# Batched context work and an earlier gather in one expert loop, a product-tree scan in the gated linear attention, and three activations moved

## The edit

- gdn_prepare: BETA's sigmoid moves behind the first exponential; SZ's silu moves to the end of ACT's part of gdn_scan.
- hgrn_projections: `project` gets `act_after`, which lets ACT do something behind a given job: the silu of the queries behind job 6, the gates of tiles 0 and 1 behind job 22. The silu of SG moves to the start of hgrn_scan, and the stage hgrn_silu is gone.
- hgrn_scan: decays are no longer grown in place. DVE makes a tree of products of neighbouring decays (`next_products`), and multiplies queries QB and keys KS in place with their sibling's product (`grown`); GpSimd does one product per latent tile. PE's turn of tile n - 1 stands in tile n behind levels 0 and 1, and the outputs of its two directions behind levels 2 and 3. On ACT `turned_keys` of tile n - 1 stands behind the gates of tile n + 1.
- experts0: `gate_up_both` and `down_both` do two steps for the latent rows, then two for the context rows. Three more places in the arena hold weights (9 in all). GpSimd fetches the rows of pair i + 2 between the two scatter-adds of pair i. PE's 8 pairs are all written out.
- experts1 (latent only) keeps its order.

The diff's core (indentation cut by 12; many lines are left out):

```
     nc.scalar.activation(TB, TB, ACT.Exp, scale=-1.0).then_inc(dc_g, 1)
+    nc.scalar.activation(BETA, AB[:, :, 8:16], ACT.Sigmoid).then_inc(cum["sum_exps"], 1)
...
+    nc.scalar.wait_ge(cum["sum_exps"], 2)
...
     for i in range(8, 12):
         token_out(i)
-    nc.scalar.activation(BETA, AB[:, :, 8:16], ACT.Sigmoid).then_inc(cum["sum_exps"], 1)
-    nc.scalar.activation(SZ, SZ, ACT.Silu)
...
+    nc.scalar.activation(SZ, SZ, ACT.Silu)
...
-def act():
...
+def queries_ready():
     nc.scalar.activation(HQ, HQ, ACT.Silu)
-    nc.scalar.activation(SG, SG, ACT.Silu)
-phase("hgrn_silu", act=act)
+def first_gates():
+    for n in range(2):
+        hgrn_gates(n)
+project("hgrn_projections", jobs, act_after={n_q + 2: queries_ready, n_q + n_z + 2: first_gates})
...
+for d in range(2):
+    z, ks = hg_decays(n, d), HKS[n % 2][d]
+    if n > 1:
...
+    ac(nc.scalar.activation(ks, z, ACT.Sigmoid, scale=-1.0))
+    ac(nc.scalar.activation(z, z, ACT.Sigmoid))
+    ac.settle()
...
+    for n in range(NT):
+        for l in range(2 if is_lat(n) else 0):
+            for d in range(2):
+                level(n, l, d)
+        if n:
+            for d in range(2):
+                turn(n - 1, d)
+        if n and not is_lat(n):
+            for d in range(2):
+                outputs(n - 1, d)
+        for l in range(2, NL if is_lat(n) else 0):
+            for d in range(2):
+                level(n, l, d)
+            if l < 4:
+                outputs(n - 1, l - 2)
+    for d in range(2):
+        turn(NT - 1, d)
+    for d in range(2):
+        outputs(NT - 1, d)
+def act():
+    nc.scalar.activation(SG, SG, ACT.Silu)
+    for n in range(NT):
...
+        if 1 < n + 1 < NT:
+            hgrn_gates(n + 1)
         for d in range(2):
...
+            if n and not is_lat(n):
+                turned_keys(n - 1, d)
         if is_lat(n):
             for d in range(2):
+                turned_keys(n - 1, d)
+            for d in range(2):
...
+    for d in range(2):
+        turned_keys(NT - 1, d)
+def turned_keys(n, d):
+    nc.scalar.wait_ge(hg["turn"], per_tile(n, d))
+    if n:
+        nc.scalar.wait_ge(hg["out"], per_tile(n - 1, d))
+    nc.scalar.activation(KRT[d], heads(bk(d, 3)[:, :]), ACT.Copy).then_inc(hg["turncopy"], 1)
...
+    for n in range(CT, NT):
         for d in range(2):
...
+    def next_products(n, d, j):
+        dv(nc.vector.tensor_tensor(products(n, d, j + 1), siblings(n, d, j, 0), siblings(n, d, j, 1), ALU.mult))
+    def grown(x, n, d, j, side, other):
+        v = split(x, j)[:, :, :, side, :]
+        by = siblings(n, d, j, other)
+        nb = P >> (j + 1)
+        by = by.rearrange("p h (b a) -> p h b a", a=1).to_broadcast([P, H, nb, 1 << j])
+        return nc.vector.tensor_tensor(v, v, by, ALU.mult)
+    def states(n, d):
...
+        for d in range(2):
+            nc.vector.wait_ge(hg["sig"], per_tile(n, d))
+        if not is_lat(n):
+            for j in range(LEVELS):
+                dv.settle()
+                for d in range(2):
+                    ins = grown(KS[n % 2][d], n, d, j, KSIDE[d], QSIDE[d])
+                    if j < LEVELS - 1:
+                        dv(ins)
+                    else:
+                        ins.then_inc(hg["fin"], 1)
+                    next_products(n, d, j)
+            if n:
+                for d in range(2):
+                    states(n - 1, d)
+            continue
+        for j in range(LEVELS):
             dv.settle()
             for d in range(2):
+                next_products(n, d, j)
+        dv.settle()
+        for d in range(2):
+            merge(n, 0, d)
+        for l in range(1, NL):
+            j = l - 1
+            for d in range(2):
+                nc.vector.wait_ge(hg["att_used"], at_level(n, l, d))
+                ins = grown(QB[n % 2][d], n, d, j, QSIDE[d], KSIDE[d])
+                if l == NL - 1:
+                    ins.then_inc(hg["qfin"], 1)
+                else:
+                    dv(ins)
+                ins = grown(KS[n % 2][d], n, d, j, KSIDE[d], QSIDE[d])
+                ins.then_inc(hg["fin" if l == NL - 1 else "cr"], 1)
...
+    m, r = divmod(q, held)
+    if r < RING:
...
 def stream_in_order(sp):
     for q, (e, r) in enumerate(order):
+        if q >= held:
...
+            sp.wait_ge(*released[first + q - RING])
         w, c = (("moe_w_gate", "moe_w_up")[r % 2], r // 2) if r < 8 else ("moe_w_down", r - 8)
         rows = t[w][l][e].rearrange("(k p) n -> p k n", p=P)[:, 2 * c:2 * c + 2, :]
...
+    def gate_up_both(i, e):
+        xl, xc = XE[:, :, e * M:e * M + CAP_L], XE[:, :, e * M + CAP_L:(e + 1) * M]
+        for jj in (0, 2):
+            wg, wu = {}, {}
+            for j in (jj, jj + 1):
+                wg[j] = held_chunk(2 * i + e, 2 * j)
+                if j == 0:
+                    nc.tensor.wait_ge(ex["silu"], at("silu", i, nh * e + 1))
+                for kk in range(2):
+                    k = 2 * j + kk
+                    for hf in range(2):
+                        mm = nc.tensor.matmul(G_[half(hf), :], xl[:, k, :], wg[j](kk, hf), start=k == 0, stop=k == KB - 1)
+                if j == 3:
+                    mm.then_inc(ex["glat"], 1)
+                wu[j] = held_chunk(2 * i + e, 2 * j + 1)
+                if j == 0:
+                    nc.tensor.wait_ge(ex["hid"], at("hid", i, nh * e + 1))
+                for kk in range(2):
+                    k = 2 * j + kk
+                    for hf in range(2):
+                        mm = nc.tensor.matmul(U_[half(hf), :], xl[:, k, :], wu[j](kk, hf), start=k == 0, stop=k == KB - 1)
+            for j in (jj, jj + 1):
+                for kk in range(2):
+                    k = 2 * j + kk
+                    for hf in range(2):
+                        mm = nc.tensor.matmul(C_[quarter(hf), :], xc[:, k, :], wg[j](kk, hf), start=k == 0, stop=k == KB - 1)
+                    if kk == 1:
+                        mm.then_inc(ex["gate"], 1)
+                    for hf in range(2):
+                        mm = nc.tensor.matmul(C_[quarter(2 + hf), :], xc[:, k, :], wu[j](kk, hf), start=k == 0, stop=k == KB - 1)
...
+        nc.tensor.wait_ge(ex["ht"], at("ht", i, nh * e + 1 + 1))
+        nc.tensor.wait_ge(ex["dl"], at("dl", i, e + 1))
+        for jj in (0, 2):
+            w = {}
+            for j in (jj, jj + 1):
+                w[j] = held_chunk(2 * i + e, 8 + j)
+                for kk in range(2):
+                    f = 2 * j + kk
+                    if gathers:
+                        gather(i + 1, f)
+                    for hf in range(2):
+                        nc.tensor.matmul(D_[half(hf), :], HT[:, f % 4, half(f // 4)], w[j](kk, hf), start=f == 0, stop=f == KB - 1)
+            if jj == 0:
+                nc.tensor.wait_ge(ex["ht"], at("ht", i, nh * e + 2 + 1))
+                nc.tensor.wait_ge(ex["dc"], at("dc", i, e + 1))
+            for j in (jj, jj + 1):
+                for kk in range(2):
+                    f = 2 * j + kk
+                    for hf in range(2):
+                        mm = nc.tensor.matmul(DC_[quarter(2 * kk + hf), :], HTC[:, f % 4, quarter(f // 4)], w[j](kk, hf),
+                                              start=j == 0, stop=j == 3)
+                mm.then_inc(ex["down"], 1)
...
         if not first_pair:
+            down_both(i - 1, 1, False)
         turn(i, 0)
+        gate_up_both(i, 1)
+        down_both(i, 0, not last_pair)
         turn(i, 1)
         if last_pair:
+            down_both(i, 1, False)
...
         if with_ctx:
+            add_rows(i, 0, first_pair)
+            if fetches:
+                fetch(i + 2)
...
```

472 lines of the change are left out of this document (197 added, 275 removed).

## What the kernel has to compute

```
xe = h[bidx, idx]                       # each of 16 experts takes its best rows: 64 latent, 32 context
hid = silu(xe @ w_gate) * (xe @ w_up)   # 1024 x 1024 each
ye = (hid @ w_down) * gate              # layer 0: latent and context rows, layer 1: latent only
zeros.at[bidx, idx].add(ye)

logf = logaddexp(log(lb), log1p(-lb) + log_sigmoid(z))    # per key channel
k = (1 - lb) * sigmoid(-z);  q = silu(p[1])
A[t, s] = sum_d q[t, d] * k[s, d] * exp(G[t, d] - G[s, d]),  s <= t,  G = cumsum(logf)
o = (q * exp(G)) @ S + A @ v
S = exp(G_last) * S + (k * exp(G_last - G)).T @ v         # forwards and backwards
```

## The kernel as it stood

| | |
|---|---|
| median of 3 runs | 2777.96 us |
| the profiled execution | 2788.23 us, span 2786.4 |
| PE busy | 2325.1 us (83%) |
| DVE, ACT, POOL busy | 941.0, 460.8, 303.1 us (34%, 17%, 11%) |
| granted TensorE clock, mean | 0.91 |
| PE on the chain that ended last | 37% |

### Profiler output for the unedited kernel

One profiled execution on the slowest core, in us unless ns is written; L12 is line 12 of the kernel. 1 busy time (PEld: TensorE's weight loads), 2 busy tenths in 40 slices (PEclk: granted clock), 3 DMA queues, 4 the chain that ended last, 5 costly groups with the idle time before them and its releaser, 6 DMA issues.

```text
span 2786.4 us, 39245 instructions
## 1 busy us (share of the span) xinstructions
PE 2325.1 (83%) x16421; PEld 1216.8 (44%) x16421; DVE 941.0 (34%) x2142; ACT 460.8 (17%) x994; POOL 303.1 (11%) x320
## 2 busy tenths in 40 slices
PE   4789999688894999999997796899356959988896
PEld 2446556577682222222222474558344712222221
DVE  0134334577534111222121207400687332221123
ACT  1224112312301000000000105300533100000000
POOL 0000000233102311101011200000142030000000
PEclk9889999778896999999999899999667979999997
DMA  7100452000402899999999212011002459999995
GB/s 260 54 31 1 174 213 106 17 3 3 159 32 87 326 357 332 350 355 363 341 346 354 75 46 77 16 61 50 27 2 94 149 223 409 409 410 410 410 410 211
DMA packets 165690, 539.90 MB, mean 194 GB/s; under 512 B 14576, under 2 KB 49840, under 8 KB 159152
## 3 DMA queue, kind: packets, MB, share of 16 engines
q1 hardware_dynamic: 149920, 492.99, 46.2%
q0 software_dynamic: 7008, 24.12, 3.0%
q10 hardware_dynamic: 8624, 20.80, 2.1%
HBM read 519.53 MB, written 18.35 MB: 193 GB/s over the span
## 4 chain that ended last, share of the span: by engine, by line
PE 37%; DMA 8%; DVE 8%; issue 7%; SPq 6%; ACT 2%; POOLq 1%; POOL 0%; ACTq 0%; DVEq 0%
PE bank L2614 7%; PE bank L458 7%; SPq L2455 6%; DMA arena<-in_moe_w_up_dram 4%; PE bank L488 4%; PE bank L2569 3%; PE bank L2554 3%; PE bank L2575 2%; PE bank L2623 2%; PE bank L2194 2%; DMA arena<-tok_ctx_dram,arena 2%; PE bank L2541 2%; DVE arena L2003 1%; DVE small L779 1%; PE bank L2526 1%
## 5 line engine op out<-in xcount | busy, mean ns | idle before, releaser
L458 PE MATMUL bank<-arena,ring 128*128 128x384 f32 (+1 forms) x704 | 247.3, 514 | 11.3 <-DVEq L2979 8.5
L2554 PE MATMUL bank<-ring,arena 128*64 128x512 f32 x896 | 218.7, 609 | 6.0 <-DMA ring<-in_moe_w_gate_dram 4.8
L2569 PE MATMUL bank<-ring,arena 128*64 128x512 f32 x896 | 212.4, 595 | 13.0 <-DMA ring<-in_moe_w_up_dram 13.0
L458 PEld LDWEIGHTS bank<-arena,ring 128*128 128x128 f32 x704 | 135.6, 193 | 122.0 <-issue 35.2
L2799 DVE TENSOR_TENSOR arena<-arena,bank 128x512 f32<-128x512 f32 x32 | 21.9, 686 | 438.8 <-PE bank L2580 315.0
L449 DVE COPY arena<-bank 128x384 f32<-128x384 f32 (+2 forms) x50 | 26.7, 534 | 360.0 <-PE bank L458 234.0
L2194 PE MATMUL bank<-ring,arena 128*128 128x256 f32 x640 | 143.3, 387 | 1.1 <-DVEq L2979 1.1
L2614 PE MATMUL bank<-ring,arena 128*64 128x512 f32 x512 | 136.3, 636 | 0.7 <-ACT arena L2701 0.7
L2691 ACT ACTIVATE arena<-bank 128x512 f32<-128x512 f32 x32 | 19.1, 597 | 710.2 <-PE bank L2554 710.2
L2614 PE MATMUL bank<-arena 128*64 128x512 f32 x512 | 127.6, 608 | 7.1 <-ACT arena L2698 6.5
L2194 PEld LDWEIGHTS bank<-ring,arena 128*128 128x128 f32 x640 | 124.0, 195 | 19.1 <-DVEq L2979 1.7
(11 more groups left out here) (382 smaller groups left out, 3262.4 us busy)
## 6 DMA issues: line engine op xcount, KB each, us to landing
ring<-in_moe_w_gate_dram SPq DMA_DIRECT2D x112, 1024.0 KB, 9.0
ring<-in_moe_w_up_dram SPq DMA_DIRECT2D x112, 1024.0 KB, 10.8
ring<-in_moe_w_down_dram SPq DMA_DIRECT2D x64, 1024.0 KB, 9.1
arena<-in_moe_w_down_dram SPq DMA_DIRECT2D x64, 1024.0 KB, 18.4
ring<-in_w_mod_dram SPq DMA_DIRECT2D x48, 1024.0 KB, 7.0
ring<-in_odd_w_in_dram SPq DMA_DIRECT2D x16, 1024.0 KB, 5.4
arena<-in_moe_w_gate_dram SPq DMA_DIRECT2D x16, 1024.0 KB, 18.8
arena<-in_moe_w_up_dram SPq DMA_DIRECT2D x16, 1024.0 KB, 19.7
```

The costliest lines, as they stand in the source:

```text
L458: mm = nc.tensor.matmul(bk[:, 0:b_ - a], lhs(k), rhs(k, a, b_), start=k == 0, stop=k == kb - 1)
L2554: mm = nc.tensor.matmul(G_[half(hf), :], xl[:, k, :], columns(g, kk, hf), start=k == 0, stop=k == KB - 1)
L2569: mm = nc.tensor.matmul(U_[half(hf), :], xl[:, k, :], columns(u, kk, hf), start=k == 0, stop=k == KB - 1)
```

## Timing with the edit

Run time went down by 2.8%.

| | before | after |
|---|---|---|
| median of the executions, us | 2779.9 | 2702.7 |
| ratio (95% interval) | | 0.972 (0.970 to 0.974) |
| span of the profiled execution, us | 2786.4 | 2700.8 |

The changed kernel took 2702.7 us (2699.8 to 2703.2, four executions). The kernel before, run beside it, took 2779.9. The forecast was 2703, so the sum was right. That it was met to 0.3 us is luck: the executions of the changed kernel alone scatter by 3.4 us, and the two large terms of the sum are off by 1.4 and 2.6 us in opposite directions. What has to be looked at is whether the terms were right.

What follows compares the result with a forecast made beforehand. PE, busy 83% of the span, was taken as the bound, with DVE's chain bounding hgrn_scan. Savings of 34 + 32 + 5.6 + 3.8 = 75.4 us take the median from 2778.0 to 2703 us, range 2665 to 2740.

Steps and rivals of the forecast that it cites:

- Experts0, -34: Experts stage with context: early gather fetch and fewer width changes bring a pair to 71.6 us, 34 us less in all.
- the width term: Experts with context: fewer changes between tile widths on PE save 0.75 us for each of 16 experts, 12 us.
- what such a segment needs: Experts with context: a segment with gathers needs 38.5 us, read from one with 1.9 us of hole and no slow steps.
- residual waits: Experts with context: allowance for waits left over, taking a pair at 71.6 us where 71.2 us was needed.
- The stall: Experts with context: PE's wait for the gather and slower clock behind it; fetching two pairs ahead saves 26 us.
- PE stays the bound, by little: Experts with context: after both edits a pair needs 71.2 us on PE, against 69.9 us for the transfers.
- hgrn_scan, -32: hgrn_scan: DVE's in-place tree of products and the new order bring the stage to 140 us, 32 us less.
- The small ones: gdn_prepare loses 5.6 us and hgrn_silu 3.8 us; the moved activations cost 0 where they go.
- (1): Rival, experts stage: the transfers bind and the pair stays at 75 us; kernel 2737 us, chance 0.06.
- (2): Rival, experts' gather: GpSimd's queue holds it until the next pair, leaving 14 of 34 us; kernel 2723, chance 0.05.
- (3): Rival, hgrn_scan: ACT's new order costs what the tree saves, each latent tile at 34 us; kernel 2735, chance 0.05.
- (4): Slower rival, experts' weights: chunks held until their context block, ring dry once per batch, 48 times; 2799 us, chance 0.04.

Runs made afterwards that it cites:

- the thinned run: Changed kernel, experts with context: every second row block of each expert's products left out except in the first step, all weights still loaded; 2667.6 us, one execution.

## Looking back

### Why the prediction was right, step by step

**Experts0, -34, measured -32.6.** The pair of 71.6 us was met, partly by two errors that cancelled. Segments without gathers were to be 34.2 - 0.75 = 33.45 and are 33.03: the width term was mis-sized, with 1.16 us an expert where nothing is gathered and 0.84 where it is, in the whole 15.7 us and not 12. It had left out the longer second slot behind each change, and took 0.19 us for a change there and back in gate and up, which is 0.29. Segments with gathers were to be 38.5 - 0.75 = 37.75 and are 38.59. The step that failed is that 38.5 us is "what such a segment needs". It was read from a segment whose hole lay in front of the transposition, and DVE had used that hole for its two hidden products. Take the hole away and DVE is late: 0.86 us, found nowhere in the prediction, and shown by the run that reorders DVE (6.4 us over the segments, 6.9 over the stage). As PE's own need 38.5 was right: the run with the old order of widths has 39.43, and less the 0.94 that the wait costs this is 38.49. The 0.4 us kept a pair for "residual waits" of weights were not needed for them, and paid for this instead. The stall itself was worth 20.8 us alone and not 26, for the same reason seen from the other side.

**The weights.** "PE stays the bound, by little" was right. The prediction's 69.9 us for the transfers of a pair stands against 68.4 in the thinned run. The margin, some 14 us from a place's release to the use of its next chunk against 7.6 us to land, was finer than it looked: in a pair the loads now take 9.8 to 14.8 us to land in the median of each kind (one row of several):

```profile
ring<-in_moe_w_gate_dram SPq DMA_DIRECT2D x5, 1024.0 KB, 14.8
```

Over the stage the median of all weight loads went from 8.4 to 12.2 us. With six places it is 8.6 again, although PE waits there: with nine places more loads are under way at once, and each takes longer. A long landing time is thus no sign of lateness. PE has not one wait for weights in the stage; without the three spare places it has 39.

**The stage's end.** 1 to 2 us were to be lost, 2.7 were. From the last turn to the barrier it takes 58.5 us instead of 55.7. DVE waits longer for the summed rows to come back, beside which the next stage's weights now run, issued from 7.3 us behind the last turn (before, from 2.7 us ahead of it). The kernel before, and after:

```profile
1500.92 16.88 SPq L3008 DMA_DIRECT2D ring<-in_odd_w_in_dram  x6
...
1534.79 1.29 DVE L2087 BATCH_NORM_STATS2 arena<-arena 128x6 f32<-128x512 f32 x2 [13.08 <-DMA arena<-sum_ctx_dram]
```

```profile
1469.06 19.75 SPq L3101 DMA_DIRECT2D ring<-in_odd_w_in_dram  x6
...
1495.57 1.29 DVE L2114 BATCH_NORM_STATS2 arena<-arena 128x6 f32<-128x512 f32 x2 [16.79 <-DMA arena<-sum_ctx_dram]
```

With six places, where the loads start 0.7 us ahead of the last turn, this tail is 56.5 us and the wait 14.9. So the late freeing is the cause of 1.9 of the 2.7 us. The last scatter-add is issued 1 us sooner behind the last turn than before, so what is lost behind it is 3.7 us in all, and about half of that stays open.

**hgrn_scan, -32, measured -34.6.** The parts, from the first DVE row of each tile: 25.5 us before tile 2 (predicted 25), then 23.0, 28.2, 27.6 (24, 28.5, 28.5) and 20.7 (22.4), then 12.8 (10.3). The mechanism, DVE late by ACT's order, is shown by the run that puts the copies first. The terms for the last tile and the end are off by 1.7 and 2.5 us, in opposite directions. One term inside the 28.5 failed: 1.7 us for GpSimd's two products beside DVE. They now run beside the state updates, which aren't slowed by it (below), and DVE's wait is 9.3 us instead of 8; the two errors cancel but for 0.4 us. The bound of 122 us for a scan without this wait was too high: 114.4 was reached.

**The small ones.** -5.6 and -3.8 were met, the sigmoid and the moved silus cost nothing where they went. The Trainium skill, "ScalarE: Activation LUTs", section "What ACT_TABLE_LOAD costs", has 2.66 us for a switch, of which 1.38 is a drain. The trace has 1.28 us for the load, the load starts 0.03 us after the exponential ends, and the sigmoid 1.29 us after the load did (442.47 to 443.76), so no drain is to be seen. The prediction's 0.6 us by that figure was added up wrong: with the sigmoid's 0.24 it is 2.66 + 0.24 - 2.04 = 0.9.

**The rivals.** (1) fell with the pair at 71.6 us and 377 GB/s, and (2) with the gather issued 43 us ahead, where the prediction had 30. (3) described the right mechanism with the wrong size: the order cost 23 us of what the tree had gained, and tiles are 28 us and not 34. (4) needs the six places. The page's rule behind (1), the Trainium skill's "DMA: Bandwidth & Descriptors", section "Where 436 GB/s comes from", has 358 GB/s as the most from HBM for a core. The trace disagrees here too: 377 in a pair, 395 with PE thinned.

### What to carry to other kernels

When a wait of the bound engine is taken away, look at what the other engines did in it: their work has been timed against that hole and becomes late by what the hole had covered (0.86 of about 3 us here). On an engine that works in order, write what the bound engine waits for ahead of what is only wanted a tile later: moving one copy before eight microseconds of gates gave 23 us. A batch that saves PE time by holding its inputs longer has to be paid for in places; here three places of 1 MB carried 46 us.
